# Attention: common minimum for the second unit's exponential, and turns ahead of scores on TensorE

### Which function is being tuned?

```python
def block_attention(q, k, v):
    ...
    scale = 1.0 / math.sqrt(dh)
    def one_block(qi):
        s = jnp.einsum('bqkgd,bskd->bkgqs', qi, k).astype(jnp.float32) * scale
        p = jax.nn.softmax(s, axis=-1).astype(v.dtype)
        return jnp.einsum('bkgqs,bskd->bqkgd', p, v)
...
def encoder_layer(...):
    ...
    attn_out = block_attention(q, k, v)
    rwkv_out = rwkv7_mix(...)
    h = x + jnp.concatenate([rwkv_out, attn_out], axis=-1) @ w_out
    return h + expert_choice_moe(rms_norm(h, norm2), w_router, ...)
```

### Which lines change?

The exponential of the first unit keeps its own minimum as its bias; that of the second takes the common minimum of both, so it waits for `nmin` instead of `nm`. One share per head is then enough, a column instead of two. The sum of a head is one `scalar_tensor_tensor` and one reciprocal, where it was a product, a sum, a reciprocal and a product. GpSimd scales the first unit by rate and share, the second by the rate. In a half step TensorE turns first, then scores, then multiplies with the values; before, it scored first.

```diff
--- before.py
+++ after.py
@@ -447,20 +447,18 @@
         q = sb(name + "q", [P, 2, GH, P], F32R)
         nm = sb(name + "nm", [P, 2, NU])
         nmin = sb(name + "nmin", [P, 2])
-        share = sb(name + "share", [P, 2, NU])
-        part = sb(name + "part", [P, 2, NU])
+        share = sb(name + "share", [P, 2])
         prob = sb(name + "prob", [P, 4, nk])
         den = sb(name + "den", [P, 2, NU])
         dsum = sb(name + "dsum", [P, 2])
-        rden = sb(name + "rden", [P, 2])
-        rate = sb(name + "rate", [P, 2, NU])
+        rate = sb(name + "rate", [P, 2])
         ph = sb(name + "ph", [P, 2, n_tiles, 2, P], F32R)
         pl = sb(name + "pl", [P, 2, n_tiles, 2, P], F32R)
         o_sb = sb(name + "o_sb", [P, 2, 2 * P])
         pS = [ps(f"{name}pS{u}", (P, NB, 512)) for u in range(NU)]
         pT = [ps(f"{name}pT{k}") for k in range(2)]
         pO = [ps(f"{name}pO{k}") for k in range(2)]
-        s = sems("id q0 q1 score nm nmin exp share part ds rd rate norm tr hi lo pv osb st0 st1 seen", name + "_")
+        s = sems("id q0 q1 score nm nmin exp share ds rate norm tr hi lo pv osb st0 st1 seen", name + "_")
         block = ctx.enter_context(nc.Block())
         live = lambda t: not isinstance(t, int) or 0 <= t < n_tiles
 
@@ -514,7 +512,8 @@
                     pool.sem_inc(s["seen"], 1)
                     for u in range(NU):
                         keys = slice(u * UW, (u + 1) * UW)
-                        pool.tensor_scalar(prob[:, h % 4, keys], prob[:, h % 4, keys], rate[:, h % 2, u:u + 1], 1.0, ALU.mult, ALU.mult).then_inc(s["norm"], 1)
+                        to_common = share[:, h % 2:h % 2 + 1] if u < NU - 1 else 1.0
+                        pool.tensor_scalar(prob[:, h % 4, keys], prob[:, h % 4, keys], rate[:, h % 2:h % 2 + 1], to_common, ALU.mult, ALU.mult).then_inc(s["norm"], 1)
 
             steps(pool, step)
 
@@ -522,15 +521,22 @@
         def _(act):
             def exps(t, h, u):
                 if live(t):
-                    act.wait_ge(s["nm"], NU * head(t, h) + u + 1)
-                    act.activation(prob[:, h % 4, u * UW:(u + 1) * UW], pS[u][:].rearrange("p k n -> p (k n)"), ACT.Exp, bias=nm[:, h % 2, u:u + 1],
+                    if u == 0:
+                        act.wait_ge(s["nm"], NU * head(t, h) + 1)
+                    else:
+                        act.wait_ge(s["nmin"], head(t, h) + 1)
+                    act.activation(prob[:, h % 4, u * UW:(u + 1) * UW], pS[u][:].rearrange("p k n -> p (k n)"), ACT.Exp,
+                                   bias=nm[:, h % 2, 0:1] if u == 0 else nmin[:, h % 2:h % 2 + 1],
                                    scale=-1.0, accum_out=den[:, h % 2, u:u + 1]).then_inc(s["exp"], 1)
 
             def shares(t, h):
 
                 if live(t):
                     act.wait_ge(s["nmin"], head(t, h) + 1)
-                    act.activation(share[:, h % 2, :], nm[:, h % 2, :], ACT.Exp, bias=nmin[:, h % 2:h % 2 + 1], scale=-1.0).then_inc(s["share"], 1)
+                    tb, hb = back(t, h, 2)
+                    if live(tb):
+                        act.wait_ge(s["norm"], NU * head(tb, hb) + 1)
+                    act.activation(share[:, h % 2:h % 2 + 1], nm[:, h % 2, 0:1], ACT.Exp, bias=nmin[:, h % 2:h % 2 + 1], scale=-1.0).then_inc(s["share"], 1)
 
             def high(t, h, k):
                 if live(t):
@@ -585,16 +591,14 @@
                 if live(t):
                     dve.wait_ge(s["exp"], NU * (head(t, h) + 1))
                     if NU == 1:
-                        dve.reciprocal(rate[:, h % 2, :], den[:, h % 2, :]).then_inc(s["rate"], 1)
+                        dve.reciprocal(rate[:, h % 2:h % 2 + 1], den[:, h % 2, :]).then_inc(s["rate"], 1)
                         return
                     dve.wait_ge(s["share"], head(t, h) + 1)
-                    dve.tensor_tensor(part[:, h % 2, :], den[:, h % 2, :], share[:, h % 2, :], ALU.mult).then_inc(s["part"], 1)
-                    dve.wait_ge(s["part"], head(t, h) + 1)
-                    dve.tensor_reduce(dsum[:, h % 2:h % 2 + 1], part[:, h % 2, :], AX.X, ALU.add).then_inc(s["ds"], 1)
+                    k = slice(h % 2, h % 2 + 1)
+                    dve.scalar_tensor_tensor(out=dsum[:, k], in0=den[:, h % 2, 0:1], scalar=share[:, k], in1=den[:, h % 2, 1:2],
+                                             op0=ALU.mult, op1=ALU.add).then_inc(s["ds"], 1)
                     dve.wait_ge(s["ds"], head(t, h) + 1)
-                    dve.reciprocal(rden[:, h % 2:h % 2 + 1], dsum[:, h % 2:h % 2 + 1]).then_inc(s["rd"], 1)
-                    dve.wait_ge(s["rd"], head(t, h) + 1)
-                    dve.tensor_scalar(rate[:, h % 2, :], share[:, h % 2, :], rden[:, h % 2:h % 2 + 1], None, ALU.mult).then_inc(s["rate"], 1)
+                    dve.reciprocal(rate[:, k], dsum[:, k]).then_inc(s["rate"], 1)
 
             def step(t, h):
                 turning = back(t, h, 2)
@@ -658,9 +662,9 @@
             def step(t, h):
                 turning, summing = back(t, h, 2), back(t, h, 4)
                 for u in range(NU):
-                    score(t, h, u)
                     for k in range(NB):
                         turn(*turning, NB * u + k)
+                    score(t, h, u)
                     for k in range(NB):
                         product(*summing, NB * u + k)
```

### What did one profiled run look like?

One profiled execution on the slowest core, in us unless ns is written; L12 is line 12 of the kernel. 1 busy time (PEld: TensorE's weight loads), 2 busy tenths in 40 slices (PEclk: granted clock), 3 DMA queues, 4 the chain that ended last, 5 costly groups with the idle time before them and its releaser, 6 DMA issues. The chain is left out here.

```text
span 4883.8 us, 142752 instructions
## 1 busy us (share of the span) xinstructions
PE 4241.8 (87%) x61165; PEld 3919.5 (80%) x61166; DVE 2991.7 (61%) x5636; ACT 2077.1 (43%) x3696; POOL 1165.1 (24%) x952
## 2 busy tenths in 40 slices
PE   6979999986999967777777778982899999999998
PEld 6868888865888866766677766762899999999998
DVE  6879999964888864444444546758444444444443
ACT  4568888854666631111111112220444444444443
POOL 4533333321443420000101213310211211212110
PEclk9989999976999979999998989985999999999999
DMA  8810000004344331121122126630655655655553
GB/s 171 185 48 23 24 23 21 21 28 117 137 147 151 124 133 56 56 68 56 56 62 62 56 64 190 205 111 11 181 173 171 186 164 176 180 170 177 173 177 106
DMA packets 519591, 542.01 MB, mean 111 GB/s; under 512 B 75200, under 2 KB 456384, under 8 KB 519104
## 3 DMA queue, kind: packets, MB, share of 16 engines
q1 hardware_dynamic: 411840, 425.00, 27.2%
q10 hardware_dynamic: 92480, 62.93, 5.4%
q0 software_dynamic: 14784, 46.57, 4.5%
HBM read 377.99 MB, written 156.43 MB: 109 GB/s over the span
## 5 line engine op out<-in xcount | busy, mean ns | idle before, releaser
L2295 DVE TENSOR_TENSOR g_wlo<-g_raw,g_whi 128x2048 fp32r<-128x2048 f32 x192 | 439.1, 2287 | 115.3 <-ACT g_whi L2257 115.3
L2257 ACT ACTIVATE g_whi<-g_raw 128x2048 fp32r<-128x2048 f32 x192 | 366.4, 1908 | 145.4 <-DMA g_raw<-expert_w_gate 145.4
L2366 PE MATMUL g_pD<-g_whi,g_hh 128*128 128x256 f32 x1536 | 417.2, 285 | 2.5 <-ACT g_o L2284 2.4
L2366 PE MATMUL g_pD<-g_wlo,g_hh 128*128 128x256 f32 x1536 | 408.1, 279 | 0.0
L517 POOL TENSOR_SCALAR saprob<-saprob,sarate 128x1024 f32<-128x1024 f32 x256 | 285.2, 1128 | 457.9 <-DVE sarate L597 457.9
L1115 PE MATMUL c_pP<-c_xh,c_whi 128*128 128x258 f32 x1120 | 329.7, 294 | 34.9 <-DMA c_gup<-g_lora_up 28.4
L540 ACT ACTIVATE saph<-sapT 128x512 fp32r<-128x512 f32 x512 | 291.7, 597 | 126.5 <-PE sapT L636 126.2
L1267 POOL TENSOR_TENSOR d_kr<-d_kr,d_fixed 128x512 f32<-128x512 f32 x80 | 103.9, 1305 | 996.9 <-ACT d_kr L1301 996.5
L581 DVE TENSOR_TENSOR sapl<-sapT,saph 128x512 fp32r<-128x512 f32 x512 | 329.1, 685 | 2.5 <-ACT saph L540 2.5
L1380 DVE TENSOR_TENSOR d_pm<-d_pP,d_fixed 128x128 f32<-128x128 f32 x400 | 114.2, 289 | 352.4 <-PE d_pP L1437 351.7
L571 DVE TENSOR_REDUCE sanm<-sapS 128x1 f32<-128x1024 f32 x256 | 312.6, 1221 | 27.0 <-PE sapS L624 17.1
(11 more groups left out here) (362 smaller groups left out, 14210.7 us busy)
## 6 DMA issues: line engine op xcount, KB each, us to landing
g_raw<-expert_w_gate SPq DMA_DIRECT2D x64, 1024.0 KB, 5.4
g_raw<-expert_w_up SPq DMA_DIRECT2D x64, 1024.0 KB, 7.7
g_raw<-expert_w_down SPq DMA_DIRECT2D x64, 1024.0 KB, 5.3
ops<-c_ops SPq DMA_DIRECT2D x40, 1024.0 KB, 4.2
d_bd<-ops SPq DMA_DIRECT2D x80, 512.0 KB, 3.8
c_xh<-xT_hi SPq DMA_DIRECT2D x10, 1032.0 KB, 6.1
c_xl<-xT_lo SPq DMA_DIRECT2D x10, 1032.0 KB, 8.4
x_in<-x SPq DMA_DIRECT2D x20, 512.0 KB, 7.0
```

The lines of the kernel that those rows point to most:

```text
L2257: act.activation(w_hi[:, Q % NBUF, :, :], raw[:, Q % NRAW, :, :], ACT.Copy).then_inc(s["g_hi"], 1)
L2295: dve.tensor_tensor(w_lo[:, Q % NBUF, :, :], raw[:, Q % NRAW, :, :], w_hi[:, Q % NBUF, :, :].bitcast(F32), ALU.subtract).then_inc(s["g_lo" ...
L2366: mm = pe.matmul(pD[k][:, 0:WB], x[:, d, k * P:(k + 1) * P], w[:, b, d, :], start=(d == 0 and i == 0), stop=(d == DC - 1 and i == len(part ...
```

### How fast was the old version?

| | before |
|---|---|
| time, median of 3 | 4889.6 us (4876.35 to 4893.4) |
| profiled execution: time, span | 4885.72 us, 4883.8 us |
| mean granted TensorE clock | 0.934 |
| busy, share of the span | PE 87%, PEld 80%, DVE 61%, ACT 43%, POOL 24% |
| attention of the sample | about 290 to 1035 us of the span |
| attention of the prompt | from about 1040 us |

### Did it help?

Change in run time: +7.8%.

| | before | after |
|---|---|---|
| time, median | 4885.06 us (4 runs) | 5280.16 us (5272.32 to 5283.23, 4 runs) |
| ratio, 95% interval | | 1.078 [1.0754, 1.0807] |
| span of the profiled execution | 4883.8 us | 5270.6 us |
| busy: PE, PEld, DVE, ACT, POOL | 87, 80, 61, 43, 24% | 81, 75, 56, 40, 22% |
| mean granted clock | 0.934 | 0.942 |

The changed kernel is 7.8% slower. Its lines are some numbers on: L640 turns, L628 scores, L657 products, L577 minimum of a unit, L582 the common minimum, L587 low parts, L546 high parts, L528 exponentials, L598 and L601 the sum and the rate, L516 the scaling by GpSimd.

What follows compares the result with a forecast made beforehand. VectorE was taken to bound the long sequence's attention at 5.76 us per head. 3.2 - 0.33 = 2.87 us per head, times 128 heads, 367 us, plus 5 us for the prompt, gave 5262 us, range 5200 to 5470.

Steps and rivals of the forecast that it cites:

- VectorE sets the pace: Long sequence's attention, kernel before: VectorE and TensorE both nearly full, VectorE limiting, two heads' low-part subtractions 5.76 us apart.
- The small operations: VectorE in the long sequence's attention: two of four small operations per head removed, saving about 0.33 us per head.
- The serial ring: Sample's attention: subtraction, turn, scores, maximum, next subtractions run serially; VectorE idles 1.60 us per half step, about 3.2 per head.
- The wait for the common minimum: Second unit's exponential in the sample's attention: waits for both units' minimum, claimed to lie outside the serial chain.
- The prompt's attention: Prompt's 32 heads: these also get a turn ahead of their scores, an estimated 5 us more in all.
- The sum: Whole kernel: 2.87 us per head times 128 heads, 367 us, plus 5 us for the prompt, giving 5262 us.
- The clock: Sample's attention, a risk: TensorE's gaps keep 1.2 GHz, some 1.3 us more per half step, toward 5600 us.
- The strongest way to the other side: Sample's attention: turn needs no fresh subtraction, only 0.33 us per head shows, 4848 us; chance of faster 0.03.

### Why was the prediction right in its main cause, and where it missed?

The main cause: with both turns ahead of the scores, TensorE's scores wait, through the turn, for VectorE's newest low part, VectorE's minimum waits for those scores, and its next low parts stand behind that minimum. What ran side by side now runs in turn. The order of TensorE's instructions alone took the kernel from 4916.73 to 5349.72 us (+8.8%); the new arithmetic alone took it to 4859.16 us (-1.2%). Together they gave 5280.16 us against 4885.06 (+7.8%). With only the first of the two turns ahead of the scores the kernel took 5140.33 us (+4.5%), and VectorE's idle time ahead of each minimum was 1.08 us instead of 1.67: the loss follows which low part the scores wait for.

- *VectorE sets the pace.* It was said that VectorE limits a head (5.76 us) although TensorE looked 100% busy. Right for the kernel before: with two small operations fewer on VectorE, TensorE's old order and its work unchanged, a head took 5.45 us. TensorE had shown 100% while its weight loads still waited 0.3 and 0.18 us per head for low parts. But TensorE's own slack was only that small: at 5.45 us these waits are gone, TensorE's scores come at an even 2.72 us, and as the trace reads it is TensorE that sets the pace.

- *The small operations save 0.33 us per head.* Right: with TensorE's old order 0.31 us (39.3 us over the sample's 128 heads), and with the new order 0.33 us (9.13 us per head with the old arithmetic, 8.80 with the new).

- *The serial ring costs 3.2 us per head, 1.60 us in each half step.* Right in kind, slightly small. The idle time ahead of each minimum is 1.67 us. The missed 0.07 us is the way from the scores' start to the minimum: it was taken as 1.13 us from a place where scores follow products, and it is 1.20 us where they follow a turn (705.30 to 706.50 us). Times 256 half steps that is 18 us; with it the 367 us predicted for the sample become 385, and the sample's low parts spanned 384.1 us more. The Trainium skill states under "Engine vs sequencer instructions" of PSUM — Partial Sum Buffer that matmuls start and complete in program order, and that VectorE's queue is a strict FIFO. The trace agrees: the scores' matmuls, whose inputs were ready, start only at 705.30, when the turn's loads, which had waited for the low part, are through at 705.31.

- *The wait for the common minimum is off the ring.* Right. In the changed kernel ScalarE idles 1.77 us ahead of the second exponential, a long wait in the profile. It is a consequence: with the old order and the same wait for the common minimum the idle time vanished, and the time fell below that of before.

- *The prompt's attention costs 5 us more.* Wrong in sign: 8 us less. The step that failed is that it was priced by order alone, and at half its size. The order does cost: minima there stood 3.43 us apart before and 3.71 after at a granted clock of 0.50 (1.2 GHz), 2.55 and 2.87 at 1.00 (2.4 GHz), the 2.55 being from the kernel with the old order and the new arithmetic. That is about 0.3 us per head, 10 us for 32. Two kernels whose clock rose equally soon, 16 us after the stage's first scores, show the same: the stage took 93.2 us with the old order and 103.5 with the new. But in the changed kernel's trace the clock rose at some 1473 us, 43 us after the first scores, where in the trace of the kernel before it stayed at 0.50 for over 100 us, and that gave back more. Nothing about the change is known to have done this (below).

- *The sum.* 372 us more were predicted (5262 against 4890) and 395 measured, and part of the closeness is luck. Between the two traces the span grew by 387 us: 384 in the sample (predicted 367), 8 less in the prompt (predicted 5 more), and 11 elsewhere, which the prediction put at nothing. The last two misses, 13 us too much and 11 too little, nearly cancel.

- *The clock might keep TensorE at 1.2 GHz in the sample, toward 5600 us.* It did not. The granted clock was between 0.50 and 0.67 in the stretches of 10 us from 290 to 330 us, then 1.00, with TensorE only 71% busy. The risk was not empty, though: in the kernel with the new order and the old arithmetic, 70% busy, the clock of this stage fell now and then, to 0.98 in the mean, and one head took 10.02 us there instead of 9.13.

- *The strongest way to the other side, 4848 us,* assumed that the turn would find its low part done. It would have needed slack in the ring. There was none: VectorE had run low parts, minimum, low parts with no gap over 0.1 us, and in the changed kernel each second turn started 0.06 us after the low part that it needs.

### What carries over to other kernels?

Before moving an instruction ahead of another in an in-order queue, follow what it waits for and who waits for its new follower. Here the move put work that depended on nothing recent (the scores) behind work that depended on the newest output of the limiting engine, whose own next input was those scores. What ran side by side then runs one after the other: VectorE's idle time times the number of half steps, 428 us, less the 39 us that the shorter arithmetic saved, gives 389 us, and the sample lost 384.

A long wait that is new in the profile (here the second exponential's for the common minimum) may be the ring's slack and not its cause; putting the order back, with that wait kept, told them apart.

An engine that sets the pace by a little gives back only that little. Cutting VectorE's small operations won 0.31 us per head, and then TensorE stood next with its own 5.45 us.

### What did the hardware show that was not expected?

The same prompt stage, with the same instructions in the same order, took 117.6 us in the kernel before and 93.2 us in the kernel with the new arithmetic and old order, by the granted clock. Stretches of the kernel before and then of that kernel (PE, PEld, DVE, ACT, POOL busy, then the clock):

```profile
1060.00:1070.00 10.00, 8.43 (x31) 6.65 (x30) 4.36 (x9) 3.72 (x10) 1.84 (x3) 0.50 0.00 0
1110.00:1120.00 10.00, 8.44 (x31) 6.76 (x30) 4.36 (x9) 4.07 (x10) 2.08 (x3) 0.50 0.17 52
1140.00:1150.00 10.00, 8.55 (x30) 7.01 (x30) 4.05 (x9) 3.66 (x11) 1.86 (x3) 0.50 0.05 15
```

```profile
1010.00:1020.00 10.00, 5.46 (x15) 3.02 (x14) 3.09 (x7) 2.82 (x7) 1.39 (x2) 0.50 0.01 2
1020.00:1030.00 10.00, 6.82 (x33) 5.17 (x32) 5.02 (x12) 4.52 (x11) 2.33 (x4) 0.73 0.08 26
1030.00:1040.00 10.00, 6.55 (x40) 5.20 (x40) 5.73 (x12) 5.47 (x15) 2.64 (x5) 1.00 0.18 52
```

In one execution the clock stayed at 1.2 GHz from the stage's first scores at 1045 us until 1150 us, with TensorE 84 to 88% busy from 1060 us on. In the other the clock rose within 20 us of the stage's start and then stayed at 2.4 GHz with TensorE 65% busy. The Trainium skill says under "What's actually happening" of TensorE: Matmul & The Clock Gate that "the default state is throttled, and activity releases the throttle"; the second execution agrees, while in the first over 100 us of this activity passed at the lower clock.

The three other traces lie between them, all with the new order: the clock rose 16 us after the stage's first scores with the order alone, 43 us with the whole change, and some 47 us with one turn ahead, where the prompt's instructions are the changed kernel's. So the order of TensorE's instructions does not decide it: with either order the clock rose after 16 us in one trace. Why one execution was released sooner than another was not tested, and one profile of each kernel cannot tell chance from a cause. The two stages above differ by 24 us, half a per cent of the kernel, so a change of this size in the prompt's attention could not be read from the total time alone.
